# Prefix and own tiles of a gated recurrent layer reordered: key blocks in pairs, square roots one slot later, gate blocks copied by VectorE with one gelu for each tile, factors one slot ahead

## The chip, the cores and the metric

The kernel runs as one program on the 8 cores of one Trainium2 chip, each core on its own quarter of one of the two sequences. The metric is the device time of the slowest core, in microseconds, median over runs. TensorE is called PE below, VectorE DVE, ScalarE ACT, GpSimd POOL and SyncE SP.

## The reference

What is computed, cut to what matters here (the cross-attention and the feed-forward part follow and are not touched):

```python
h = rms_norm(x, mix_norm_g)
z = h @ w_in                                    # 1024 -> 4 x 512
lru_x, lru_gate, conf_a, conf_b = split(z)
lru_x = causal_dwconv(lru_x, lru_conv_w, lru_conv_b)        # 4 taps
r = sigmoid(lru_x @ w_a + b_a); i = sigmoid(lru_x @ w_x + b_x)   # 8 heads of 64
a = exp(-8 * r * softplus(-lam)); u = sqrt(1 - a*a) * (i * lru_x)
h_t = a_t * h_(t-1) + u_t                       # scan over positions
y_lru = h_t * gelu(lru_gate)
c = causal_dwconv(conf_a * sigmoid(conf_b), conf_conv_w, conf_conv_b)   # 31 taps
c = silu(layer_norm(c))
x = x + concat(y_lru, c) @ w_out
x = x + attention(rms_norm(x), k and v from rms_norm(mem))   # 256 memory tokens
x = x + (gelu(dwconv3(g)) * u) @ w_down
```

## The kernel before, in words

A core owns 2048 positions. The recurrence needs the state at their start, so the core first runs the recurrent branch alone over a prefix of 6112 positions, and then over its own 2080. Channels lie on the partitions, positions along the free dimension. The 512 channels are 4 blocks of 128.

**Tiles and slots.** The prefix is 12 tiles (t = 0 to 11; eleven of 512 positions, one of 480), the own part 5 tiles of 416 positions (t = 12 to 16). Each tile has 4 slots, one for each channel block j, so a slot is n = 4t + j, with 68 slots and a few behind them that only drain. All engines walk through the slots in the same order, each with its own program (`pe_lru`, `act_lru`, `dve_lru`, `pool_lru`), and meet on semaphores. No scheduler moves anything: the order is what the functions write out, helped by four small tables, KVS (in which slots the key and value blocks run), SQB (in which slots ScalarE takes square roots), SCN (in which slots VectorE scans) and ZU/CU (which semaphore frees each PSUM bank).

**What PE does in slot n.** The x block of w_in (`pe_z "x"`, 8 matmuls), in own tiles also the b block; the 4-tap convolution of the slot before (`pe_conv4`, 4 matmuls against diagonal matrices D4, and one for the bias); in own tiles the a block; the two gate matmuls of slot n-2 (`pe_gates`, lines 452 and 456, into PSUM banks 6 and 7, one bank each). So a slot is 15 matmuls in the prefix and 31 in an own tile. In slot j = 0 comes the Gram matrix of the next tile (`pe_gram`, line 391, 32 small matmuls), whose diagonal gives the norms, in slot j = 2 the spreading of the finished norm factors over the partitions (`pe_factors`, line 402). Both write PSUM bank 0. In slot j = 1 of the tile after an own tile the four gelu gate blocks of the whole tile run last (`pe_z "g"`, 32 matmuls): here these are called the g blocks. The z blocks x, b, a and g share two PSUM banks (`zbank`) in turn.

**Keys and values.** 8 key blocks of 128 rows and 4 value blocks of 128x512 are computed in the prefix, two blocks in slot j = 3 of tiles 4 to 9, behind the gates, all in PSUM bank 0. ScalarE copies each out (lines 560 and 563) before the next may start, and before the next Gram matrix.

**What ScalarE does in slot n.** A copy of the convolution (line 542, even slots; VectorE line 668 has the odd ones), in own tiles the tanh of the b block (line 550), then four passes for slot n-2: tanh (507), tanh (510), exp (513), exp (516). Then the copy of the factors (527) in slot j = 2, the copies of the key and value blocks, and the square root (569) over all four blocks of a tile; it takes two prefix tiles at a time in slots 9, 17, 25, 33 and 41 and then one tile at a time. In own tiles four gelus (579) read the g blocks out of PSUM, and these gelus free the banks. Square root, gelu and exp each bring a table load (ACT_TABLE_LOAD).

**What VectorE does in slot n.** The squares for the next tile's norm (593, 595, in slot j = 1), the product of slot n-3 (633), the copy or scaling of the x block (657 in the prefix, 660 in own tiles), the odd convolution copies (668), the product of the a block with the tanh (683), and at last the scans of SCN: a product (606), the scan (620), and in own tiles the product with the gelu (626). Prefix scans run 10 slots behind, two in each of slots 48 to 52, and 6 slots behind from then on.

**What GpSimd does.** It issues nearly all loads, finishes the norm factors (`pool_rs`, lines 696 and 699), carries three columns from tile to tile (707), scales w_in (720), and multiplies the x tile of the next own tile by its factors, 8 products of 128x416 (line 740, slot j = 2). PE waits for these 8 at the start of each own tile. Behind them it issues the load of a later x tile.

**Start and end.** In `pool_setup` the first loads go out in the order x tile 0, w_in, x tile 1, BD (gate weights), lcbrow (convolution bias), memory, x tile 2, and the 16 diagonal matrices D4 are built (line 266). PE needs D4, BD and lcbrow before slot 0. After slot 73 DVE and POOL build the 124 diagonal matrices of the 31-tap convolution (lines 905 and 810), and that convolution opens the next stage.

## Time and profile before

| what | us |
|---|---|
| median of 3 runs (lowest, highest) | 1538.98 (1538.09, 1618.65) |
| the profiled execution, its own time | 1538.81 |
| its span, slowest core (core 5) | 1537.3 |
| spans of the 8 cores | 1532.7 to 1537.3 |
| PE, DVE, ACT, POOL busy in the span | 1308.3, 897.6, 660.2, 262.1 |
| mean granted PE clock of the cores | 0.936 to 0.942 |

The profiled execution is 0.17 us from the median of the runs. All 8 cores lie within 5 us of each other, and the two dies' medians are 1535.5 and 1536.0, so core 5 stands for the program. The stage that the change touches is the first 558 us. "Granted clock" is the share of PE's full clock of 2.4 GHz; half of it is 1.2 GHz. In the rows, "R", "WS", "X" and "xsreg" are large regions of on-chip memory that hold many named tiles, and "ps" is PSUM.

### The profile page before, as it was taken

How to read it: one execution, taken by the hardware profiler on the slowest of the kernel's cores; microseconds unless marked ns; L12 is line 12 of the kernel's file. 1: busy time of each engine (PE TensorE's matmuls, PEld its weight loads, DVE VectorE, ACT ScalarE, POOL GpSimd, SP SyncE). 2: the span in 40 equal slices, each digit the busy share in tenths (PEclk: the TensorE clock that was granted, in tenths of full speed). 3: DMA queues.
4: the chain of work that ended last, by engine and by line, in shares of the span. 5: the costliest groups of instructions: out<-in, count | busy, mean ns of one | idle time of the engine just before them, and what ended most of it. 6: DMA issues, size and time to landing. Idle time of an engine off the chain costs nothing.

```text
span 1537.3 us, 24416 instructions; the slowest of 8 cores (1532.7 to 1537.3 us)
## 1 busy us (share of the span) xinstructions
PE 1308.3 (85%) x7756; PEld 717.7 (47%) x7756; DVE 897.6 (58%) x1611; ACT 660.2 (43%) x1092; POOL 262.1 (17%) x458
## 2 busy tenths in 40 slices
PE   3978779677686759999779978899999999999894
PEld 2544334334343325555445544545555555555453
DVE  3476466854443583445456665866666666666665
ACT  0767675844434613224445543333333333333432
POOL 4222136531232060000000002101010010100011
PEclk9998898988888979999989999999999999999997
DMA  8656721110110067004400001403205050500015
GB/s 135 100 88 89 110 42 37 23 23 1 23 23 1 1 183 146 1 0 67 71 2 2 1 1 15 69 1 43 41 2 82 1 82 1 68 16 1 31 59 132
DMA packets 36684, 69.71 MB, mean 45 GB/s; under 512 B 1616, under 2 KB 27344, under 8 KB 34384
## 3 DMA queue, kind: packets, MB, share of 16 engines
q0 software_dynamic: 30416, 51.19, 22.0%
q1 hardware_dynamic: 6144, 16.95, 3.8%
q8 instruction: 67, 1.10, 0.3%
q14 instruction: 57, 0.47, 0.1%
HBM read 110.93 MB, written 8.39 MB: 78 GB/s over the span
## 4 chain that ended last, share of the span: by engine, by line
PE 63%; DVE 10%; ACT 10%; issue 9%; POOL 4%; DMA 2%; DVEq 1%; ACTq 0%; POOLq 0%
PE ps L219 57%; POOL R L740 2%; PE ps L391 2%; DMA R<-lcbrow 2%; DVE R L1473 1%; PE ps L989 1%; ACT R L1426 1%; ACT X L569 1%; DVE R L1476 1%; DVE R L1486 1%; ACT R L1432 1%; ACT X L513 1%; PE ps L452 1%; POOL WS L810 1%; DVE R L1210 1%
## 5 line engine op out<-in xcount | busy, mean ns | idle before, releaser
L219 PE MATMUL ps<-R,WS 128*128 128x410 bf16 (+2 forms) x3584 | 697.1, 349 | 91.8 <-POOL R L740 27.2
L219 PEld LDWEIGHTS ps<-R,WS 128*128 128x128 bf16 x3584 | 351.0, 100 | 405.4 <-issue 153.8
L219 PE MATMUL ps<-WS 128*128 128x410 bf16 x1388 | 254.0, 339 | 13.9 <-POOL WS L810 13.8
L219 PEld LDWEIGHTS ps<-WS 128*128 128x128 bf16 x1388 | 136.1, 98 | 122.7 <-issue 17.8
L1423 ACT ACTIVATE R<-ps 128x410 f32<-128x410 f32 x120 | 61.4, 512 | 297.1 <-PE ps L219 295.9
L1473 DVE SCALAR_TENSOR_TENSOR R<-R,pvs 128x410 f32<-128x410 f32 x120 | 77.4, 645 | 154.8 <-ACT R L1426 149.6
L1494 DVE TENSOR_TENSOR X<-ps,X 128x410 f32<-128x410 f32 x240 | 128.9, 576 | 2.8 <-DVE X L1494 0.9
L219 PE MATMUL ps<-R 128*128 128x512 bf16 (+3 forms) x424 | 105.6, 366 | 11.3 <-DVE R L1263 5.3
L1303 POOL COPY R<-R 128x2 f32<-128x2 f32 x96 | 22.2, 232 | 395.7 <-ACT R L1423 395.7
L1476 DVE SCALAR_TENSOR_TENSOR R<-R,pvs 128x410 f32<-128x410 f32 x120 | 77.5, 646 | 13.9 <-DVE R L1473 1.8
L1432 ACT ACTIVATE R<-R 128x410 f32<-128x410 f32 x120 | 65.2, 544 | 42.3 <-DVE R L1476 42.3
L1426 ACT ACTIVATE R<-ps,pvs 128x410 f32<-128x410 f32 x120 | 82.6, 688 | 0.0
L1486 DVE TENSOR_TENSOR R<-R,ps 128x410 bf16<-128x410 f32 x120 | 69.0, 575 | 18.0 <-ACT R L1432 9.0
L507 ACT ACTIVATE X<-ps,sm 128x512 f32<-128x512 f32 (+2 forms) x68 | 44.9, 660 | 65.6 <-PE ps L452 65.4
L219 PE MATMUL ps<-xsreg,WS 128*128 128x416 bf16 (+2 forms) x256 | 60.3, 388 | 12.0 <-POOL xsreg L740 7.2
L219 PEld LDWEIGHTS ps<-R 128*128 128x128 bf16 x424 | 39.5, 99 | 62.5 <-issue 29.6
L707 POOL COPY R<-R 128x3 bf16<-128x3 bf16 x64 | 16.1, 252 | 288.0 <-PE ps L219 287.9
L657 DVE TENSOR_TENSOR R<-ps,R 128x512 bf16<-128x512 f32 (+1 forms) x48 | 32.9, 685 | 47.5 <-PE ps L219 47.5
L620 DVE TENSOR_TENSOR_SCAN R<-X,R 128x512 f32<-128x512 f32 (+1 forms) x36 | 56.5, 1570 | 6.2 <-DVE X L606 6.2
L633 DVE SCALAR_TENSOR_TENSOR X<-X,ps 128x512 f32<-128x512 f32 (+2 forms) x68 | 43.8, 644 | 25.1 <-ACT X L510 25.1
L516 ACT ACTIVATE X<-X,sm 128x512 f32<-128x512 f32 (+2 forms) x68 | 53.6, 788 | 6.3
L606 DVE TENSOR_TENSOR X<-X 128x512 f32<-128x512 f32 (+2 forms) x68 | 47.0, 691 | 10.8 <-ACT X L569 10.8
(183 smaller groups left out, 1536.3 us busy)
## 6 DMA issues: line engine op xcount, KB each, us to landing
WS<-w_up POOLq DMA_DIRECT2D x24, 512.0 KB, 11.8
X<-xor SPq DMA_DIRECT2D x5, 1640.0 KB, 20.7
R<-xpt POOLq DMA_DIRECT2D x8, 1024.0 KB, 10.7
y<-X SPq DMA_DIRECT2D x8, 820.0 KB, 6.1
WS<-w_down POOLq DMA_DIRECT2D x6, 1024.0 KB, 21.1
WS<-w_in POOLq DMA_DIRECT2D x8, 512.0 KB, 14.4
xsreg<-xpt POOLq DMA_DIRECT2D x4, 1024.0 KB, 10.8
WS<-w_kv POOLq DMA_DIRECT2D x8, 512.0 KB, 14.8
```

The lines of the kernel that those rows point to most:

```text
L219: ins = h.matmul(out, l, r, start=(i == 0), stop=(i == len(pairs) - 1))
L507: h.activation(out=om_[:, 0:W], in_=PS[6][:, 0:W], func=AF.Tanh, scale=0.5, bias=SM(S_HBA, j)).then_inc(tr_done, 1)
L516: h.activation(out=om_[:, 0:W], in_=om_[:, 0:W], func=AF.Exp, scale=SM(S_CLA, j), bias=SM(S_CLA, j)).then_inc(om_done, 1)
L606: h.tensor_tensor(out=u_[:, 0:W], in0=u_[:, 0:W], in1=om_[:, 0:W], op=ALU.mult).then_inc(u_done, 1)
L620: h.tensor_tensor_scan(out=hb[:, 0:W], data0=a_[:, 0:W], data1=u_[:, 0:W], initial=init, op0=ALU.mult, op1=ALU.add).then_inc(scan_done, 1)
L1423: h.activation(out=graw_of(gi, wi, c)[:, 2:2 + WC], in_=PS[n % 2][:, 0:WC], func=AF.Copy).then_inc(gr_done, 1)
L1426: h.activation(out=acc[c], in_=PS[n % 2][:, 0:WC], func=AF.Identity, scale=P("fcw", 48 + hc), bias=P("fcb", hc)).then_inc(tap2, 1)
L1432: h.activation(out=acc[c], in_=acc[c], func=AF.Gelu_apprx_tanh).then_inc(fgelu, 1)
L1473: h.scalar_tensor_tensor(out=a_, in0=g_[:, 0:WC], scalar=P("fcw", hc), in1=a_, op0=ALU.mult, op1=ALU.add).then_inc(tap0, 1)
L1476: h.scalar_tensor_tensor(out=a_, in0=g_[:, 1:1 + WC], scalar=P("fcw", 24 + hc), in1=a_, op0=ALU.mult, op1=ALU.add).then_inc(tap1, 1)
L1486: h.tensor_tensor(out=hd[:, c, :], in0=acc[c], in1=PS[2 + n % 2][:, 0:WC], op=ALU.mult).then_inc(hid_done, 1)
L1494: h.tensor_tensor(out=XT[wi][:, nb, :], in0=PS[5 + u % 3][:, 0:WC], in1=XT[wi][:, nb, :], op=ALU.add).then_inc(xadd3, 1)
```

## The change

PE: the g blocks stand ahead of the gates in their slot, and so do the key and value blocks; the factors of the next tile run in slot j = 1 of own tiles. There are now 8 key and value pieces instead of 12, one in slot j = 3 of each of tiles 4 to 11: two key blocks fill the two halves of bank 0, and one copy takes both out. ScalarE: the square roots over two tiles move from slot 8m+9 to 8m+10, behind the factors; the four gelus become one of 1664 columns in place. VectorE: it copies the four g blocks out of PSUM at the end of its slot and so frees the banks; the scans of the prefix run 11 slots behind; of the 8 products that scale the first own tile it does 4. GpSimd: the first factors (`pool_rs(h, 0)`) stand ahead of D4, and the loads of the memory and of x tile 2 behind D4; lcbrow and BD are loaded ahead of x tile 1.

```diff
...
             load_x(h, 0)
             load_w(h, WIN, w_in, 512, 0, d_wina)
+            h.dma_start(out=lcbrow[:], in_=lcbd).then_inc(d_lcb, 16)
+            h.dma_start(out=BD[:], in_=bdd).then_inc(d_bd, 16)
             load_x(h, 1)
-            h.dma_start(out=BD[:], in_=bdd).then_inc(d_bd, 16)
-            h.dma_start(out=lcbrow[:], in_=lcbd).then_inc(d_lcb, 16)
             h.memset(ones_s[:], 1.0 / 512.0).then_inc(pool_init, 1)
             h.memset(ones1[:], 1.0).then_inc(pool_init, 1)
             h.memset(neghT[:], -0.5).then_inc(pool_init, 1)
             h.memset(ss[:], 1.0).then_inc(pool_init, 1)
             h.memset(rs[:], 1.0).then_inc(pool_init, 1)
             h.memset(zx[:, :, 0:3], 0.0).then_inc(pool_lrus, 1)
-            h.dma_start(out=mixreg[:, 0:2048], in_=memd).then_inc(d_mem, 16)
-            load_x(h, 2)
+            h.wait_ge(pool_init, 6)
+            pool_rs(h, 0)
             h.wait_ge(dve_setup.sem, 2)
             h.wait_ge(d_pv, 16)
             for kk in range(16):
                 h.tensor_scalar(out=D4[:, kk, :], in0=identf[:], scalar1=P("lcw", kk), scalar2=None,
                                 op0=ALU.mult).then_inc(pool_d4, 1)
-            h.wait_ge(pool_init, 6)
+            h.dma_start(out=mixreg[:, 0:2048], in_=memd).then_inc(d_mem, 16)
+            load_x(h, 2)
...
-                    ZU.append((gelu_done, n - 5 + q - 4 * NPT + 1))
+                    ZU.append((gc_done, n - 5 + q - 4 * NPT + 1))
...
         for m in range(5):
-            SQB[8 * m + 9] = [2 * m, 2 * m + 1]
+            SQB[8 * m + 10] = [2 * m, 2 * m + 1]
         for t in range(10, NT):
             SQB[4 * t + 5] = [t]
 
         SCN = {}
         for s in range(N):
-            SCN.setdefault(s + 10 if s < 38 else 48 + (s - 38) // 2 if s < 48 else s + 6, []).append(s)
+            SCN.setdefault(s + 11 if s < 38 else 49 + (s - 38) // 2 if s < 48 else s + 6, []).append(s)
 
 
         KVS = {}
-        for i in range(12):
-            KVS.setdefault(4 * (4 + i // 2) + 3, []).append(i)
+        for i in range(8):
+            KVS.setdefault(4 * (4 + i) + 3, []).append(i)
+
+        FJ = lambda t: 1 if t >= NPT else 2
...
-            if i < 8:
-                mm_group(h, PS[0][:, 0:256], [(WK[:, k, i * 128:(i + 1) * 128], mT[:, k, :])
-                                              for k in range(8)]).then_inc(kv_mm, 1)
+            if i < 4:
+                mm_group(h, PS[0][:, 0:256], [(WK[:, k, 2 * i * 128:(2 * i + 1) * 128], mT[:, k, :]) for k in range(8)])
+                mm_group(h, PS[0][:, 256:512], [(WK[:, k, (2 * i + 1) * 128:(2 * i + 2) * 128], mT[:, k, :])
+                                                for k in range(8)]).then_inc(kv_mm, 1)
             else:
-                mc, nh = (i - 8) // 2, (i - 8) % 2
+                mc, nh = (i - 4) // 2, (i - 4) % 2
                 mm_group(h, PS[0][:, :], [(mT[:, k, mc * 128:(mc + 1) * 128], WV[:, k, nh * 512:(nh + 1) * 512])
                                           for k in range(8)]).then_inc(kv_mm, 1)
...
-                    h.wait_ge(hn_done, 8 * (t - NPT + 1))
+                    h.wait_ge(hn_done, hn_n(t))
+                    h.wait_ge(hnd_done, hnd_n(t))
...
                     pe_conv4(h, n - 1)
                 if own:
                     pe_z(h, "a", n, 1024 + j * 128)
+                if j == 1 and t - 1 >= NPT:
+                    for q in range(4):
+                        pe_z(h, "g", n - 5 + q, 512 + q * 128)
+                for i in KVS.get(n, []):
+                    pe_kv(h, i, n)
                 if 0 <= n - 2 < N:
                     pe_gates(h, n - 2)
                 if n == 12:
                     pe_factors(h, None)
                 if j == 0 and t + 1 < NT:
                     pe_gram(h, t + 1)
-                if j == 2 and t + 1 < NT:
+                if j == FJ(t) and t + 1 < NT:
                     pe_factors(h, t + 1)
                 if n == 11:
                     pe_gram(h, None)
-                for i in KVS.get(n, []):
-                    pe_kv(h, i, n)
-                if j == 1 and t - 1 >= NPT:
-                    for q in range(4):
-                        pe_z(h, "g", n - 5 + q, 512 + q * 128)
...
-                if j == 2 and t + 1 < NT:
+                if j == FJ(t) and t + 1 < NT:
                     act_factors(h, t + 1)
                 for i in KVS.get(n, []):
                     h.wait_ge(kv_mm, i + 1)
-                    if i < 8:
-                        h.activation(out=kT[:, i, :], in_=PS[0][:, 0:256], func=AF.Copy).then_inc(kv_a, 1)
+                    if i < 4:
+                        h.activation(out=kT[:, 2 * i:2 * i + 2, :].rearrange("p k n -> p (k n)"), in_=PS[0][:, :],
+                                     func=AF.Copy).then_inc(kv_a, 1)
                     else:
-                        mc, nh = (i - 8) // 2, (i - 8) % 2
+                        mc, nh = (i - 4) // 2, (i - 4) % 2
...
                 for ts in SQB.get(n, []):
@@ -569,15 +577,9 @@
                     h.activation(out=om4_of(ts)[:, :, 0:W], in_=om4_of(ts)[:, :, 0:W], func=AF.Sqrt,
                                  scale=SM(S_NHM2, mi), bias=SM(S_HM2, mi)).then_inc(sq2_done, 1)
                 if j == 1 and t - 1 >= NPT:
-                    W = WT[t - 1]
-                    for q in range(4):
-                        m = n - 5 + q
-                        u = zu_of["g", m]
-                        h.wait_ge(z_mm, u + 1)
-                        if m >= 4 * NPT + 4:
-                            h.wait_ge(mixl_done, m - 4 * NPT - 3)
-                        h.activation(out=gsb[:, q, 0:W], in_=zbank(u)[:, 0:W],
-                                     func=AF.Gelu_apprx_tanh).then_inc(gelu_done, 1)
+                    h.wait_ge(gc_done, 4 * (t - NPT))
+                    h.activation(out=gsb[:, :, 0:416], in_=gsb[:, :, 0:416],
+                                 func=AF.Gelu_apprx_tanh).then_inc(gelu_done, 1)
...
-                h.wait_ge(gelu_done, 4 * o + j + 1)
+                h.wait_ge(gelu_done, o + 1)
...
                 for s in SCN.get(n, []):
                     dve_scan(h, s)
+                if j == 2 and NPT <= t + 1 < NT and len(DVE_K(t + 1)) > 0:
+                    norm_x(h, t + 1, DVE_K(t + 1), hnd_done)
+                if j == 1 and t - 1 >= NPT and n < N + 2:
+
+                    for q in range(4):
+                        m = n - 5 + q
+                        u = zu_of["g", m]
+                        h.wait_ge(z_mm, u + 1)
+                        if m >= 4 * NPT + 4:
+                            h.wait_ge(mixl_done, m - 4 * NPT - 3)
+                        h.tensor_copy(out=gsb[:, q, 0:416], in_=zbank(u)[:, 0:416]).then_inc(gc_done, 1)
...
+        POOL_K = lambda t: range(4) if t == NPT else range(8)
+        DVE_K = lambda t: range(4, 8) if t == NPT else range(0)
+        hn_n = lambda t: sum(len(POOL_K(i)) for i in range(NPT, t + 1))
+        hnd_n = lambda t: sum(len(DVE_K(i)) for i in range(NPT, t + 1))
+
+        def norm_x(h, t, ks, done):
+            x = xt(t)
+            h.wait_ge(rsb_done, SQ_N(t))
+            for k in ks:
+                h.tensor_tensor(out=x[:, k, :], in0=x[:, k, :], in1=rsb[t % 2][:, 0:416], op=ALU.mult).then_inc(done, 1)
...
-            if t == 10:
-                h.wait_ge(kv_mm, 12)
+            if t == 11:
+                h.wait_ge(kv_mm, 8)
                 h.memset(cinb[:, :, 0:30], 0.0).then_inc(pool_lrus, 1)
...
-            pool_rs(h, 0)
             for n in range(max(SCN) + 1):
                 t, j = n // 4, n % 4
...
                 if j == 2 and NPT <= t + 1 < NT:
-                    x = xt(t + 1)
-                    h.wait_ge(rsb_done, SQ_N(t + 1))
-                    for k in range(8):
-                        h.tensor_tensor(out=x[:, k, :], in0=x[:, k, :], in1=rsb[(t + 1) % 2][:, 0:416],
-                                        op=ALU.mult).then_inc(hn_done, 1)
+                    norm_x(h, t + 1, POOL_K(t + 1), hn_done)
...
-            h.wait_ge(gelu_done, 20)
+            h.wait_ge(gc_done, 20)
...
```

On GpSimd, at the start of the program (ss and rs are the sums and the factors, TENSOR_SCALAR on identf builds D4, memt is the memory), before:

```order
L258 MEMSET ss 128x8
L259 MEMSET rs 128x8
L260 MEMSET R 128x4x3
L261 DMA R<-memt 128x2048
L242 DMA xsreg<-xpt 128x4096
L266 TENSOR_SCALAR R<-identf,pvs 128x128 x16
L696 TENSOR_SCALAR rs<-ss 128x4
L699 TENSOR_TENSOR rs<-rs,neghT 128x4
```

and now:

```order
L259 MEMSET ss 128x8
L260 MEMSET rs 128x8
L261 MEMSET R 128x4x3
L709 TENSOR_SCALAR rs<-ss 128x4
L712 TENSOR_TENSOR rs<-rs,neghT 128x4
L267 TENSOR_SCALAR R<-identf,pvs 128x128 x16
L269 DMA R<-memt 128x2048
L243 DMA xsreg<-xpt 128x4096
```

The factors moved ahead of the 16 diagonal matrices, and two loads behind them.

On PE, in slots 57 and 58 of own tile 14 (R,WS x32 are the g blocks of tile 13, R,BD the gates, identf,rs the factors), before:

```order
L219 MATMUL ps<-xsreg,WS 128x416 x8
L452 MATMUL ps<-R,BD 128x416
L456 MATMUL ps<-R,BD 128x416
L219 MATMUL ps<-R,WS 128x416 x32
L219 MATMUL ps<-xsreg,WS 128x416 x16
L219 MATMUL ps<-R 128x416 x4
L219 MATMUL ps<-ones,R 128x416
L219 MATMUL ps<-xsreg,WS 128x416 x8
L452 MATMUL ps<-R,BD 128x416
L456 MATMUL ps<-R,BD 128x416
L402 MATMUL ps<-identf,rs 128x104 x4
```

and now:

```order
L220 MATMUL ps<-xsreg,WS 128x416 x8
L220 MATMUL ps<-R,WS 128x416 x32
L457 MATMUL ps<-R,BD 128x416
L461 MATMUL ps<-R,BD 128x416
L406 MATMUL ps<-identf,rs 128x104 x4
L220 MATMUL ps<-xsreg,WS 128x416 x16
```

The g blocks went ahead of the gates, and the factors are a slot earlier.

On ScalarE, at the same place (X,sm 128x4x416 is the square root, ps to WS x4 and WS to WS the gelu), before:

```order
L513 ACTIVATE X<-X,sm 128x416
L516 ACTIVATE X<-X,sm 128x416
L569 ACTIVATE X<-X,sm 128x4x416
L579 ACTIVATE WS<-ps 128x416 x4
L550 ACTIVATE WS<-ps 128x416
```

and now:

```order
L519 ACTIVATE X<-X,sm 128x416
L522 ACTIVATE X<-X,sm 128x416
L534 ACTIVATE R<-ps 128x416
L577 ACTIVATE X<-X,sm 128x4x416
L581 ACTIVATE WS<-WS 128x1664
L557 ACTIVATE WS<-ps 128x416
```

The factors' copy (534) now precedes the square root, and one gelu stands for four.

## Rows read from the trace of the kernel before

**Rows 1.** Busy time by stretch (us, PE, PEld, DVE, ACT, POOL, PEclk, DMA).

```profile
94.44:310.62 216.18, 173.94 (x982) 85.29 (x982) 145.49 (x184) 145.64 (x198) 81.57 (x87) 0.90 0.37 59
310.62:395.89 85.27, 64.17 (x360) 33.75 (x361) 44.39 (x60) 38.85 (x57) 23.62 (x29) 0.88 0.06 11
395.89:491.55 95.66, 70.91 (x393) 37.00 (x394) 38.03 (x58) 41.64 (x62) 23.02 (x31) 0.86 0.10 18
491.55:558.35 66.80, 41.50 (x198) 20.25 (x198) 39.00 (x70) 31.41 (x45) 13.72 (x32) 0.83 0.08 27
```

**Rows 2.** Waits of PE from 0 to 560 us (total, times, longest).

```profile
PE ps L219 <- POOL R L740: 27.2, 4, 10.4
PE ps L219 <- ACT WS L579: 22.8, 5, 4.8
PE ps L452 <- ACT X L507: 15.3, 5, 3.3
PE ps L219 <- ACT R L560: 7.9, 4, 2.5
```

**Rows 3.** Timeline of start and end of the touched part (start, us, instruction, [idle before]).

```profile
7.03 9.30 POOL L266 TENSOR_SCALAR R<-identf,pvs 128x128 bf16<-128x128 f32 x16
...
24.22 1.04 POOL L699 TENSOR_TENSOR rs<-rs,neghT 128x4 f32<-128x4 f32 x1
...
28.73 3.57 PE L219 MATMUL ps<-R,WS 128*128 128x512 bf16 x8 [1.28 <-DMA R<-lcbrow]
...
544.82 16.98 POOL L810 TENSOR_SCALAR WS<-identf,pvs 128x128 bf16<-128x128 f32 x40 [47.08 <-PE ps L219]
...
550.72 21.36 DVE L905 TENSOR_SCALAR WS<-identf,pvs 128x128 bf16<-128x128 f32 x84 [0.18 <-DVE R L626]
```

**Rows 4.** Timeline of PE and ACT in prefix tiles 4 and 5 (slots 16 to 24).

```profile
111.88 1.95 PE L391 MATMUL ps<-xsreg 128*128 128x128 bf16 x32
...
113.67 1.89 PE L219 MATMUL ps<-R,WS 128*128 128x512 bf16 x8
...
120.27 1.28 ACT L569 ACT_TABLE_LOAD   x1
121.57 4.08 ACT L569 ACTIVATE X<-X,sm 128x2048 f32<-128x2048 f32 x2
...
127.79 0.58 PE L452 MATMUL ps<-R,BD 128*128 128x512 bf16 x1 [3.26 <-ACT X L507]
...
130.82 1.87 PE L219 MATMUL ps<-R,WS 128*128 128x256 bf16 x8 [1.87 <-ACT R L527]
...
133.98 1.87 PE L219 MATMUL ps<-R,WS 128*128 128x256 bf16 x8 [1.29 <-ACT R L560]
...
139.80 1.95 PE L391 MATMUL ps<-R 128*128 128x128 bf16 x32
...
162.37 1.95 PE L391 MATMUL ps<-R 128*128 128x128 bf16 x32
```

**Rows 5.** Timeline of own tile 15 (slots 61 to 64).

```profile
459.14 2.98 PE L219 MATMUL ps<-xsreg,WS 128*128 128x416 bf16 x16
...
463.21 1.77 ACT L569 ACTIVATE X<-X,sm 128x1664 f32<-128x1664 f32 x1
465.00 1.28 ACT L579 ACT_TABLE_LOAD   x1
...
466.96 5.24 PE L219 MATMUL ps<-xsreg,WS 128*128 128x416 bf16 x16 [4.84 <-ACT WS L579]
...
482.36 8.93 POOL L740 TENSOR_TENSOR R<-R 128x416 bf16<-128x416 bf16 x8 [6.04 <-ACT R L527]
...
491.55 4.89 PE L219 MATMUL ps<-R,WS 128*128 128x416 bf16 x16 [7.15 <-POOL R L740]
```

**Rows 6.** Durations on DVE by line, whole span (min/median/max ns).

```profile
L606 DVE TENSOR_TENSOR X<-X x68: 579/681/1483, 77.8 to 547.7; 128x512 f32<-128x512 f32 x44, 128x416 f32<-128x416 f32 x20, 128x480 f32<-128x480 f32 x4
L660 DVE CAST R<-ps x20: 579/587/594, 313.7 to 526.4; 128x416 bf16<-128x416 f32 x20
```

8 lines of the change are left out of this document (5 added, 3 removed).

## The prediction

> **What bounds the kernel now.** I read first the busy time by stretch, then PE's waits, then the timeline at the places where the waits are long. The stretches [rows 1] show that up to 558 us PE has holes: from 94 to 311 us (prefix tiles 3 to 11) it is busy 173.94 of 216.18 us, in own tiles 12 and 13 64.17 of 85.27, in tiles 14 and 15 70.91 of 95.66, at a granted clock of 0.86 to 0.90. DVE is at 67% in the prefix and 40% in tiles 14 and 15. No engine is full: the chains between them set the time, and PE is the place where they all show. PE's waits [rows 2] name them: 27.2 us in four waits on GpSimd's product of x with the factors (a fifth stands in a row of its own, for the tile in the other buffer), 22.8 us in five waits on the gelu (almost 5 each), 15.3 us in five waits on the tanh of line 507, 7.9 us on the copy of a key block.
>
> The timeline shows how each arises. In the prefix [rows 4] ACT needs 1.28 + 4.08 + 1.28 = 6.64 us for a pair of square roots with the table loads on both sides. PE waits 3.26 us for PSUM bank 6, then 1.87 us before the first key block (the factors' copy stands behind the square root on ACT), then 1.29 us between the two key blocks. After these waits the clock is at 1.2 GHz: 8 matmuls of 256 columns take 1.87 us, twice their full-speed time. Tile 4 so takes 139.80 - 111.88 = 27.9 us, tile 5 22.6 us. In an own tile [rows 5] PE issues two g blocks (16 matmuls, 2.98 us), waits 4.84 us for square root (1.77), table load (1.28) and first gelu, and later 7.15 us for POOL's 8 products (8.93 us), after which 16 matmuls take 4.89 us instead of 2.98. Tiles 14 and 15 together take 95.66 us [rows 1], 47.8 each.
>
> **The work of PE in a tile.** A matmul of 416 columns is 2.98 / 16 = 0.186 us [rows 5], less at its overlapped start: 31 of them make a slot of 5.7 us. A prefix slot is 15 matmuls of about 0.23 us (1.89 / 8, rows 4) = 3.45 us. A Gram matrix costs 113.67 - 111.88 = 1.8 us, the factors I put at 0.9 (a quarter of the Gram's matmuls, in a slower type), the g blocks at 6.0 (2 x 2.98), a pair of key blocks at 1.8. Every other estimate below is laid out by hand along the program order with these.
>
> **Start: +6 us.** POOL built D4 from 7.03 to 16.3 us, while it waited for nothing else; the first factors came out at 25.3 us and PE began slot 0 at 28.73 [rows 3]. Now D4 stands behind the factors: 25.3 + 9.30 = 34.6, and PE waits for D4, so it starts about 6 us later. The same kind of instruction costs 16.98 / 40 = 0.42 us later in the program [rows 3], which would make 6.8 for 16: the bounds are +3.5 and +6, and I take the instruction's own row. The load of lcbrow, whose landing gave the last 1.28 us of wait, comes earlier and so gives nothing. x tile 2, issued some 28 us later than now because it stands behind D4, has some 20 us (four slots and more) until its Gram matrix and seems hidden; if it isn't, a few us more.
>
> **Prefix: -24 us.** KV work is the same (key pairs still 16 matmuls), but spread over 8 tiles. A tile without square root: 4 x 3.45 + 1.8 + 0.9 + 1.8 = 18.3 us against 22.6 in tile 5. The wait between two blocks is gone, and the factors' copy ends about 3.5 us after the gates, when PE is still in x and convolution of the next slot. A tile with square roots: ACT now does gates, factors' copy, then the roots. With PE's Gram at 0, the gates of slot 2 end at 8.7, ACT's four passes at 11.4, copy 11.9, roots 17.3 (1.28 + 4.08), convolution copy 17.9, table 19.1, the two tanh 20.3. PE reaches the gates of the next slot 0 at 17.8 and waits about 2; the key copy is out at 22.6, so the Gram waits another 1.7: 22.6 us against 27.9 in tile 4. Tile 3 stays at 17.4. Tiles 4 to 9: 3 x (22.6 + 18.3) = 122.7, plus 1.4 where GpSimd's scaling of w_in holds up the factors. Tiles 10 and 11 now carry value blocks: 22.6 + 20.6 = 43.2, which includes that own tile 12's scaling is shared by POOL and DVE. Sum 184.7 against 216.18 [rows 1], that is -31.5; tile 2, whose memory Gram waited for the roots in the same way, gives -3. Against this I set half-clock time after the new, shorter waits: five places of about 2 us (8 slow matmuls of 512 columns cost some 1.7 more), +10. Net -24. Bounds: -34 with no half clock; -5 if the stall is only moved (below).
>
> **Sharing the products of tile 12.** POOL needs 8.93 us for 8 [rows 5]. DVE in place of four: a DVE op on 416 columns is 0.58 us [rows 6], so 2.3 us beside POOL's 4.5. But while POOL runs them, DVE's products of line 606 reach 1.48 us instead of 0.58 [rows 6], so four could cost 4 to 6. Either way they end near POOL's four, and I count 4 us gained, inside the 20.6 above; bounds 0 and 4.5.
> The Trainium skill (GPSIMD Engine Reference, Specifications) says that GpSimd's interfaces to SBUF are shared with VectorE and that instructions with two SBUF inputs contend. The trace agrees by its 1.48 against 0.58. If the two took strict turns, sharing would gain nothing, and the gain in the sum would be 4 us smaller.
>
> **Own tiles 14 and 15: -17 us.** DVE's copy of a g block costs 0.59 us by line 660 [rows 6]. In slot 1 DVE ends the a block's product 0.7 us after PE's a block, then a scan with its two products (2.5 us), then the first copy is out at +3.8. PE has issued g0 and g1 by +3.0, so it waits about 0.9 instead of 4.84, and g is done at +7, gates +7.4. From there ACT: four passes to 2.7, factors' copy 3.3, roots with load 6.3, gelu load 7.6, gelu of 1664 columns 9.4 (1.77 like the root of the same size, rows 5), tanh of slot 2's b block 9.9. PE does factors (0.9) and slot 2 (5.7), then needs the bank that this tanh frees: it waits 2.5 to 3 us. DVE, behind the same tanh and slowed by POOL, holds the a block of slot 3 about 1 us. POOL's products start behind slot 2's convolution at +5.4 and end at +14.3, when PE, at slot 3's end, is at +17.5: the wait of 7.15 and the slow start are gone. Sum for a tile: 4 x 5.7 + 1.8 + 0.9 + 6.0 = 31.5 of work, 0.9 + 2.7 + 1.3 + 0.5 of waits, and 1 to 2 of half clock: 38 to 39 against 47.8, so -9 a tile, and -17 for the two with rounding down. The next x load is issued at about +15 and lands 8 us later, just as its Gram matrix needs it. Bounds: -22, and -6 if the scan ahead of the copies and the later tanh cost twice what I lay out.
>
> **Own tiles 12 and 13: -8 us.** The same gain in tile 13, but two scans stand in each of slots 49 to 53 (before 48 to 52), so DVE is about 7 us a slot and slot 53 has both scans ahead of the copies: g2 waits 2.7 instead of 0.9. I lay out 75 us against 85.27 [rows 1], and take 77. Bounds -2 to -11.
>
> **Tile 16 and the tail: 0.** The g blocks of tile 16 now precede the last gates, which costs 9 us before the last roots, and the last four scans wait for one gelu behind all four copies. I get the last mixing product 1 to 2 us later than now, after 3 us saved in slots 64 to 67 and a slow start less. But DVE's diagonal matrices, which start at 550.72 and then run beside POOL's until 561.8 [rows 3], would run alone. Bounds -4 to +4.
>
> **Sum.** +6 - 24 - 17 - 8 + 0 = -43 on the span of 1537.3. The profiled execution's own time is 1538.81, 1.5 above its span and 0.2 below the median; so 1538.8 - 43 = 1496 us.
>
> **Rivals.** (1) *The prefix stall is only moved.* The key copy and the roots now lie between the same Gram matrices, and each wait brings the half clock back. For it: the roots' 6.64 us remain on ACT, and ACT is busy 145.64 us of what would be 195. Against it: the copy of the factors no longer waits. Prefix -5 instead of -24: 1515, within 2%. (2) *The gain in own tiles is halved*, because every g block now passes DVE behind its scan and ACT gets its gates 6 us later in slot 1. Own tiles -12 instead of -25: 1509. (3) *Slower.* The clock. In place of one long wait PE has four short ones in each own tile, and in the prefix one more place with a wait. If these leave PE at 1.2 GHz for most of slots 48 to 68, a tile's 31.5 us of work becomes 63, with its waits 66 against 47.8: +18 in each of tiles 13 to 15, +54, against -19 in prefix and start: 1574. It decides from the point at which waits of 1 to 3 us do what 7.15 us does now [rows 5]; the waits of 1 to 2 us on DVE in tile 12 did not stop the stretch from running at 0.88 [rows 1]. (4) *It doesn't do what it says* at the start: that the reordering of the loads brings w_in earlier and with it everything. It would give 1490; but w_in has only x tile 0 ahead of it, as before.
>
> **Chances.** Forecast 0.72, rival 1 0.12, rival 2 0.10, rival 3 0.03, rival 4 0.03. A change of 2% (31 us), to 1508, is about what a measurement of this kernel tells from none. The forecast's own range, 1478 to 1512, holds it some 9 times in 10; with rival 1 the range goes to 1519. Faster by over 2%: 0.72 x 0.93 + 0.10 x 0.4 + 0.03 = 0.74; slower by over 2%: 0.03; the rest, 0.23, lies within.
>
> **What would show it.** In the new profile: POOL's D4 from 25 to about 34 us and the first x block of PE behind it; the Gram matrices of the prefix 18 to 23 us apart, without a wait between key halves; PE waits on POOL's products only ahead of tile 12; in each own tile short waits on DVE's copies and one of 2 to 3 us on the tanh of line 557; own tiles 37 to 40 us apart. The prediction is wrong if the Gram matrices after roots still lie 27 us apart, if the granted clock from 310 us on falls below 0.8, or if slot 0 starts before 32 us.

## The result and the profile after

| | before | after |
|---|---|---|
| median of the runs (2 before, 3 after), us | 1538.5 | 1501.8 |
| profiled execution, its own time | 1538.81 | 1501.77 |
| its span (core 5 before, core 1 after) | 1537.3 | 1500.2 |

The ratio of the times is 0.976 with a 95% interval of 0.974 to 0.979: faster by 2.4%. The forecast was 1496.0. The medians here and below leave out executions in which one die ran at a lower clock; of e_prefix below that leaves one run, so it has no interval.

The busy time by stretch of the kernel after, cut at the same places of the program as [rows 1] (columns: stretch and its length, busy time of PE, weight loads, DVE, ACT and POOL with their instructions, granted clock, DMA share, GB/s). The cuts are the starts of slot 0, of the Gram matrix in slot 12 (tile 3), of slots 48, 56 and 64, and of the long convolution:

```profile
0.00:33.40 33.40, 5.62 (x41) 5.15 (x42) 7.81 (x37) 2.09 (x3) 15.95 (x36) 0.78 0.71 107
33.40:95.78 62.38, 56.08 (x326) 28.94 (x327) 27.74 (x41) 41.84 (x58) 14.47 (x31) 0.91 0.81 117
95.78:294.47 198.69, 174.30 (x981) 91.33 (x982) 152.58 (x186) 143.79 (x192) 78.53 (x82) 0.92 0.42 66
294.47:368.46 73.99, 61.31 (x361) 32.77 (x362) 46.70 (x64) 37.04 (x53) 23.15 (x31) 0.93 0.09 16
368.46:445.17 76.71, 63.79 (x394) 35.06 (x392) 42.96 (x68) 40.47 (x56) 22.10 (x29) 0.98 0.10 20
445.17:520.14 74.97, 40.80 (x199) 19.82 (x197) 44.10 (x83) 33.02 (x43) 23.45 (x48) 0.80 0.04 13
520.14:1500.20 980.06, 892.49 (x5460) 504.90 (x5460) 590.66 (x1160) 358.32 (x669) 81.94 (x200) 0.97 0.24 43
```

Stage by stage the change of 37.1 us in the span comes out so. The last column but one sets the medians of the 8 cores against each other, each stage measured on every core of the two profiles; it is surer than two single cores.

| stage | before | after | change | change of the medians of 8 cores | forecast |
|---|---|---|---|---|---|
| to slot 0 | 28.73 | 33.40 | +4.7 | +5.6 | +6 |
| slot 0 to slot 48 | 281.89 | 261.07 | -20.8 | -21.6 | -24 |
| own tiles 12, 13 | 85.27 | 73.99 | -11.3 | -11.3 | -8 |
| own tiles 14, 15 | 95.66 | 76.71 | -19.0 | -18.5 | -17 |
| tile 16 to the long convolution | 66.80 | 74.97 | +8.2 | +8.8 | 0 |
| the rest | 978.95 | 980.06 | +1.1 | +0.5 | 0 |

The sixth row of the stretches is the odd one: in it PE is busy 40.80 of 74.97 us at a granted clock of 0.80, where tiles 14 and 15 run at 0.98. PE's waits up to 560 us, against [rows 2] (engine and line waited for, total us, times, longest):

```profile
PE ps L220 <- DVE WS L925: 23.1, 1, 23.1
PE ps L220 <- ACT WS L557: 13.2, 5, 3.5
PE ps L220 <- DVE WS L699: 11.9, 5, 5.9
...
PE ps L220 <- POOL R L267: 7.6, 1, 7.6
```

The waits on POOL's products (27.2 us) and on the gelu (22.8 us) have left the head of the list. Where the gelu held a bank, DVE's copy (line 699) now does, 5 times for 11.9 us; the tanh behind the single gelu (line 557) holds PE 5 times for 13.2 us; D4 (line 267) holds slot 0 for 7.6 us. The longest wait is the one before the long convolution: 23.1 us up to DVE's diagonal matrices, which themselves are only its last 4.9 us; the rest is the chain from the last gates over roots and scans, shown below.

The timeline at the start of after, which answers to [rows 3] (start, duration, engine, line, operation, out<-in, count, idle time ahead and its releaser):

```profile
22.58 1.04 POOL L712 TENSOR_TENSOR rs<-rs,neghT 128x4 f32<-128x4 f32 x1
23.64 9.30 POOL L267 TENSOR_SCALAR R<-identf,pvs 128x128 bf16<-128x128 f32 x16
...
23.77 2.04 PE L406 MATMUL ps<-identf,rs 128*128 128x128 f32 x8 [8.49 <-POOL rs L712]
...
33.40 3.57 PE L220 MATMUL ps<-R,WS 128*128 128x512 bf16 x8 [7.59 <-POOL R L267]
```

PE's rows of tile 4 in after, from its first Gram matrix to the next tile's, against [rows 4] (line 395 is a Gram matrix, 457 and 461 the gates):

```profile
115.47 1.95 PE L395 MATMUL ps<-xsreg 128*128 128x128 bf16 x32
...
135.62 0.38 PE L457 MATMUL ps<-R,BD 128*128 128x512 bf16 x1 [2.31 <-ACT X L513]
...
138.28 3.57 PE L395 MATMUL ps<-R 128*128 128x128 bf16 x32 [1.72 <-ACT R L567]
...
158.26 1.95 PE L395 MATMUL ps<-R 128*128 128x128 bf16 x32
```

The tile with roots takes 138.28 - 115.47 = 22.8 us (22.6 laid out), with waits of 2.31 and 1.72 at the two places named. But the second wait is followed by a Gram matrix at 1.2 GHz, 3.57 us where it takes 1.95 at 2.4 GHz, and that falls into the next tile, which takes 20.0 us (to 158.26) instead of the 18.3 laid out. Tiles 10 and 11, which now carry value blocks, run from the first of these two Gram matrices to slot 48 at 294.47:

```profile
245.79 1.94 PE L395 MATMUL ps<-xsreg 128*120 128x120 bf16 x32
...
271.18 2.79 PE L395 MATMUL ps<-R 128*104 128x104 bf16 x32 [1.71 <-ACT R L571]
```

They take 25.4 + 23.3 = 48.7 us.

PE in own tile 15, slots 61 to 63, with the waits on the copy, the tanh and DVE's cast that the forecast named; the wait of 7.15 us on POOL [rows 5] is gone:

```profile
423.42 2.97 PE L220 MATMUL ps<-xsreg,WS 128*128 128x416 bf16 x16 [1.12 <-DVE WS L699]
...
436.21 2.97 PE L220 MATMUL ps<-R,WS 128*128 128x416 bf16 x16 [2.94 <-ACT WS L557]
...
441.90 2.78 PE L220 MATMUL ps<-R,WS 128*128 128x416 bf16 x8 [1.73 <-DVE R L662]
```

PE, DVE and ACT at the end of the own tiles in after (slot 66 to the convolution); this is where the forecast missed:

```profile
473.55 4.27 PE L220 MATMUL ps<-R,WS 128*128 128x416 bf16 x16 [3.47 <-ACT WS L557]
...
481.76 1.08 DVE L622 TENSOR_TENSOR_SCAN WS<-X,WS 128x416 f32<-128x416 f32 x1 [0.24 <-DVE X L608]
...
482.07 2.97 PE L220 MATMUL ps<-R,WS 128*128 128x416 bf16 x16
...
485.34 1.08 DVE L622 TENSOR_TENSOR_SCAN WS<-X,WS 128x416 f32<-128x416 f32 x1 [0.24 <-DVE X L608]
...
488.43 1.08 DVE L622 TENSOR_TENSOR_SCAN WS<-X,WS 128x416 f32<-128x416 f32 x1 [0.24 <-DVE X L608]
...
490.20 1.08 DVE L699 COPY WS<-ps 128x416 f32<-128x416 f32 x2
490.93 5.70 PE L220 MATMUL ps<-R,WS 128*128 128x416 bf16 x16 [5.88 <-DVE WS L699]
...
496.43 0.48 PE L457 MATMUL ps<-R,BD 128*128 128x416 bf16 x1
...
500.98 1.77 ACT L577 ACTIVATE X<-X,sm 128x1664 f32<-128x1664 f32 x1
...
504.06 1.59 ACT L581 ACTIVATE WS<-WS 128x1664 f32<-128x1664 f32 x1
...
515.24 16.99 DVE L925 TENSOR_SCALAR WS<-identf,pvs 128x128 bf16<-128x128 f32 x84 [0.18 <-DVE R L628]
```

Slots 68 and 69 have no x or a block, so PE comes to the first two g blocks of tile 16 at 482.07, while DVE is still at the scan of slot 67 (481.76) and has those of slots 68 and 69 ahead of its copies, with no hole of over 0.3 us. The first copy starts at 490.20: PE stands for 5.88 us and then runs 16 matmuls at 1.2 GHz, 5.70 us instead of 2.97. The last gates, on which the last roots, the last scans and the diagonal matrices wait, start 14.4 us after the g blocks. In before they had to wait for DVE's copy of the convolution only, 4.4 us after the start of slot 68, and the g blocks stood behind them:

```profile
528.91 0.87 PE L219 MATMUL ps<-R 128*128 128x416 bf16 x4
...
533.26 0.51 PE L452 MATMUL ps<-R,BD 128*128 128x416 bf16 x1 [2.62 <-DVE R L668]
```

### The profile page after: what moved, and what is told of

It reads as the page before. It is cut to its first block, busy times and chain, and to the rows that moved or that the text cites. A ratio compares the mean times of both kernels' runs of the same rounds, so it can differ in the third digit from the quotient of the medians.

```text
span 1500.2 us, 24419 instructions; the slowest of 8 cores (1496.4 to 1500.2 us)
## 1 busy us (share of the span) xinstructions
PE 1294.4 (86%) x7756; PEld 718.0 (48%) x7756; DVE 912.5 (61%) x1635; ACT 656.6 (44%) x1073; POOL 259.6 (17%) x454
## 3 DMA queue, kind: packets, MB, share of 16 engines
q0 software_dynamic: 30416, 51.19, 22.8%
## 4 chain that ended last, share of the span: by engine, by line
PE 64%; DVE 14%; issue 9%; ACT 9%; POOL 2%; DMA 1%; DVEq 1%; ACTq 0%; POOLq 0%
PE ps L220 56%; PE ps L395 2%; DVE R L1493 2%; ACT R L1446 1%; DVE R L1496 1%; DVE WS L622 1%; DVE X L608 1%; PE ps L1009 1%; DMA WS<-w_in 1%; DVE R L1506 1%; ACT R L1452 1%; PE ps L457 1%; PE ps L406 1%; ACT WS L1175 1%; DVE X L1521 1%
## 5 line engine op out<-in xcount | busy, mean ns | idle before, releaser
L220 PE MATMUL ps<-R,WS 128*128 128x410 bf16 (+2 forms) x3584 | 684.2, 345 | 68.6 <-DVE X L1514 14.3
L220 PEld LDWEIGHTS ps<-R,WS 128*128 128x128 bf16 x3584 | 346.7, 99 | 373.5 <-issue 119.2
L220 PE MATMUL ps<-WS 128*128 128x410 bf16 x1388 | 254.2, 339 | 23.2 <-DVE WS L925 23.1
L1496 DVE SCALAR_TENSOR_TENSOR R<-R,pvs 128x410 f32<-128x410 f32 x120 | 77.5, 646 | 13.2 <-DVE R L1493 0.9
L513 ACT ACTIVATE X<-ps,sm 128x512 f32<-128x512 f32 (+2 forms) x68 | 44.8, 659 | 91.1 <-PE ps L457 90.4
L1506 DVE TENSOR_TENSOR R<-R,ps 128x410 bf16<-128x410 f32 x120 | 69.0, 575 | 17.4 <-ACT R L1452 9.0
L608 DVE TENSOR_TENSOR X<-X 128x512 f32<-128x512 f32 (+2 forms) x68 | 52.5, 772 | 17.1 <-ACT X L577 17.1
L220 PE MATMUL ps<-xsreg,WS 128*128 128x416 bf16 (+2 forms) x256 | 54.5, 360 | 6.6 <-ACT WS L557 2.9
L549 ACT ACTIVATE R<-ps 128x512 bf16<-128x512 f32 (+2 forms) x34 | 19.3, 568 | 77.5 <-PE ps L220 77.5
## 6 DMA issues: line engine op xcount, KB each, us to landing
WS<-w_up POOLq DMA_DIRECT2D x24, 512.0 KB, 11.9
WS<-w_in POOLq DMA_DIRECT2D x8, 512.0 KB, 14.6
```

The source lines that it names most:

```text
L220: ins = h.matmul(out, l, r, start=(i == 0), stop=(i == len(pairs) - 1))
L513: h.activation(out=om_[:, 0:W], in_=PS[6][:, 0:W], func=AF.Tanh, scale=0.5, bias=SM(S_HBA, j)).then_inc(tr_done, 1)
L608: h.tensor_tensor(out=u_[:, 0:W], in0=u_[:, 0:W], in1=om_[:, 0:W], op=ALU.mult).then_inc(u_done, 1)
L1496: h.scalar_tensor_tensor(out=a_, in0=g_[:, 1:1 + WC], scalar=P("fcw", 24 + hc), in1=a_, op0=ALU.mult, op1=ALU.add).then_inc(tap1, 1)
L1506: h.tensor_tensor(out=hd[:, c, :], in0=acc[c], in1=PS[2 + n % 2][:, 0:WC], op=ALU.mult).then_inc(hid_done, 1)
```

## The experiments

Each kernel is the one after, with the edit shown, unless it is said to start from before. "Slot 0", "slot 48" and "convolution" are the times in the profile at which PE starts these. In each cell the first figure is of the slowest core, the second the median of the 8 cores. The total is the median of the runs, the ratio that to runs of before made beside them: these took 1538.6 us with e_start, e_prefix, e_own and e_order, 1539.4 with e_tail, e_nocopy, e_fj2 and e_both2, and 1541.0 with e_roots, e_kvlast, e_noshare and e_diag.

Times between two marks are surer than totals: from the start of the convolution on the instructions of PE are the same in all kernels, and this part took 974 to 984 us. How sure they are, equal code shows. Up to slot 48 after, e_order, e_tail, e_nocopy and e_fj2 are the same, and their medians of 8 cores are 259.0 to 260.7 us; behind slot 48 after, e_start, e_roots, e_kvlast and e_noshare are the same, with 224.2 to 227.4.

| kernel | slot 0 | slot 0 to 48 | slot 48 to convolution | total | ratio to before, 95% |
|---|---|---|---|---|---|
| before | 28.7 / 28.6 | 281.9 / 280.7 | 247.7 / 247.6 | 1538.5 | |
| after | 33.4 / 34.2 | 261.1 / 259.1 | 225.7 / 226.6 | 1501.8 | 0.974 to 0.979 |
| e_start | 26.2 / 26.3 | 259.0 / 257.6 | 226.6 / 224.2 | 1492.3 | 0.968 to 0.972 |
| e_prefix | 28.3 / 28.0 | 263.3 / 262.3 | 248.2 / 248.2 | 1520.1 | one run |
| e_own | 27.9 / 27.9 | 277.8 / 277.5 | 226.1 / 226.1 | 1515.1 | 0.983 to 0.986 |
| e_order | 34.6 / 34.4 | 259.4 / 259.1 | 207.3 / 205.6 | 1483.1 | 0.962 to 0.966 |
| e_tail | 34.3 / 34.2 | 258.8 / 259.0 | 217.4 / 216.6 | 1493.9 | 0.969 to 0.973 |
| e_nocopy | 33.5 / 34.1 | 261.1 / 259.9 | 226.6 / 223.1 | 1495.9 | 0.970 to 0.974 |
| e_fj2 | 35.0 / 34.3 | 260.9 / 260.7 | 250.0 / 249.7 | 1528.6 | 0.990 to 0.994 |
| e_roots | 34.4 / 34.5 | 263.2 / 261.9 | 228.4 / 225.5 | 1508.5 | 0.971 to 0.984 |
| e_kvlast | 35.6 / 34.8 | 259.5 / 259.7 | 226.1 / 226.1 | 1505.9 | 0.972 to 0.980 |
| e_noshare | 34.8 / 34.8 | 263.3 / 263.2 | 227.4 / 227.4 | 1507.5 | 0.971 to 0.983 |
| e_both2 | 25.9 / 26.1 | 258.4 / 257.5 | 204.1 / 204.7 | 1474.0 | 0.956 to 0.959 |
| e_diag | 27.1 / 26.8 | 259.3 / 257.0 | 200.4 / 200.9 | 1470.9 | 0.949 to 0.957 |

**e_start: D4 and the loads ahead of the first factors again** (lcbrow and BD stay ahead of x tile 1).

```diff
+            h.dma_start(out=mixreg[:, 0:2048], in_=memd).then_inc(d_mem, 16)
+            load_x(h, 2)
...
-            h.wait_ge(pool_init, 6)
-            pool_rs(h, 0)
```

> The changed kernel with one part undone: GpSimd builds D4 ahead of the first factors again and issues the loads of the memory and of x tile 2 ahead of D4; lcbrow and BD stay ahead of x tile 1. Theory (D4 behind the factors is what PE waits for at slot 0, 7.59 us): the first x block starts 6 to 7.5 us earlier, near 26 us, and the kernel takes 1502.6 - 6.5 = 1496 us. Rival (the early loads compete with w_in and x tile 0, which landed 1.6 us earlier on this profile): slot 0 starts near 28.5 us and the kernel takes 1498 us. Rival (the time is given back at the first wait in the prefix): 1502 us with slot 12 at the same time.

Slot 0 starts 7.2 us earlier (7.9 by the medians) and the total falls by 9.5. PE's and POOL's rows of e_start:

```profile
23.19 1.04 POOL L712 TENSOR_TENSOR rs<-rs,neghT 128x4 f32<-128x4 f32 x1
24.38 2.04 PE L406 MATMUL ps<-identf,rs 128*128 128x128 f32 x8 [8.09 <-POOL rs L712]
26.22 3.62 PE L220 MATMUL ps<-R,WS 128*128 128x512 bf16 x8
```

Slot 0 now follows the factors at once, 1.8 us behind the start of their matmuls; in after it is 9.6 us behind them, in before 3.3 (the wait for lcbrow, which the earlier load removes). So D4 behind the factors costs 6.3 us against before and 7.8 against what the earlier load of lcbrow would have given. Nothing is bought with it: slots 0 to 48 take no longer in e_start.

**e_prefix and e_own: the two halves of the change, each alone on before** (both without the new start). e_prefix has the key and value pieces, the roots at 8m+10 and the scans; e_own has the g blocks, the copies, the one gelu, the factors in slot 1 and the shared products.

```diff
-            SQB[8 * m + 9] = [2 * m, 2 * m + 1]
+            SQB[8 * m + 10] = [2 * m, 2 * m + 1]
```

(e_prefix, one of its lines; e_own is after with this line and the key and value pieces set back.)

> The kernel before with the prefix part alone: key blocks in pairs, one key or value piece in slot 3 of tiles 4 to 11 ahead of the gates, roots in slot 8m+10 behind the factors, prefix scans one slot later. Own tiles and start as before. Theory (the parts are separate): slots 12 to 48 take about 199 us instead of 216, tile 2 gives 3 more, so 1539 - 20 = 1519 us. Rival (the scans that now reach into slot 53 meet the gelus that free the banks): tile 13 loses 2 to 4 us, 1522 us. Rival (the prefix gain needs the start of the new kernel): under 10 us, 1530 us.

> The kernel before with the own-tile part alone: g blocks ahead of the gates and copied by VectorE, one gelu a tile, factors in slot 1 of own tiles, products of tile 12 shared. Prefix and start as before. Theory: tiles 12 and 13 give 11 us, 14 and 15 give 19, the last tile with the tail costs 8: 1539 - 22 = 1517 us. Rival (tile 12 gains through the value blocks and the later scans of the new prefix, not by the shared products): tiles 12 and 13 give 6, 1522 us.

By the medians of the cores, e_prefix takes 18.4 us off slots 0 to 48 and nothing off the rest; e_own takes 21.5 off the own tiles and 3.2 off the prefix, where the first own tile's products lie. The halves add up: 18.4 + 3.2 = 21.6 against 21.6 in after, 21.5 against 21.0. Neither needs the other.

**e_order: the g blocks behind gates and factors again; DVE still copies them.**

```diff
-                if j == 1 and t - 1 >= NPT:
-                    for q in range(4):
-                        pe_z(h, "g", n - 5 + q, 512 + q * 128)
...
                 if n == 11:
                     pe_gram(h, None)
+                if j == 1 and t - 1 >= NPT:
+                    for q in range(4):
+                        pe_z(h, "g", n - 5 + q, 512 + q * 128)
```

> The changed kernel with the g blocks behind the gates and the factors again, in every own tile; VectorE still copies them and one gelu follows. Theory (what is left in an own tile is ScalarE's chain: its gates come 6 us later because the g blocks stand ahead of them, and so the tanh that PE waits for 2.9 us; and in the last tile this delay stands ahead of the last roots): the waits on the tanh go, 4 x 3 us, and the last tile with the tail falls from 75 to 66 us: 1502.6 - 20 = 1483 us. Rival (the gelu waits for the copies anyway, and so does the tanh behind it): waits stay, only the tail gives 5 us: 1498 us. Rival (VectorE's place for the copies, behind its scan, sets the tail): 1502 us.

The own tiles and the tail become 18.4 us shorter (21.0 by the medians). PE's waits of e_order, over the same 560 us as above:

```profile
PE ps L220 <- DVE WS L925: 20.8, 1, 20.8
...
PE ps L220 <- DVE WS L699: 4.7, 3, 2.7
...
PE ps L220 <- ACT WS L557: 0.9, 1, 0.9
```

The waits on the copy fall from 11.9 to 4.7 us, those on the tanh from 13.2 to 0.9. With gates and factors first, ACT gets its passes some 6 us earlier in slot 1 (the four g blocks are 2 x 2.97), so roots, table loads and gelu are done when slot 2 needs the bank; and the scan ahead of DVE's copies is done by the time PE comes to the g blocks. The copy is good; its place in the order took back as much as it could give, as e_nocopy below shows.

**e_tail: slot 69 alone as before** (its g blocks behind the last gates, four gelus from PSUM).

```diff
-                if j == 1 and t - 1 >= NPT:
+                if j == 1 and t - 1 >= NPT and n < N:
...
+                if n == N + 1:
+                    for q in range(4):
+                        pe_z(h, "g", n - 5 + q, 512 + q * 128)
```

> The changed kernel with the last tile alone as before: in slot 69 the g blocks stand behind the last gates and ScalarE's four gelus read them from PSUM; nothing else changes, tiles 12 to 15 keep copies and one gelu. Theory (the +8 us of the last tile come from g blocks and copies ahead of the last gates, roots and scans): the stretch from slot 64 to the convolution falls from 75 to 66 to 67 us, 1494 us in all. Rival (the tail is long because slots 64 to 67 wait for the tanh of tile 15's chain): it stays at 73 us or more, 1501 us.

Slot 48 to the convolution is 8.2 us shorter (10.0 by the medians); the tail had grown by 8.2 (8.8). PE at the end of e_tail (line 588 is the gelu of this kernel):

```profile
493.48 2.97 PE L220 MATMUL ps<-R,WS 128*128 128x416 bf16 x16 [3.42 <-ACT WS L588]
```

The wait of 3.42 us on the gelu stands behind the last gates here, where it costs nothing; the convolution follows at 510.55.

**e_nocopy: e_order with the gelus reading PSUM, without DVE's copies.**

```diff
-                    h.wait_ge(gc_done, 4 * (t - NPT))
-                    h.activation(out=gsb[:, :, 0:416], in_=gsb[:, :, 0:416],
-                                 func=AF.Gelu_apprx_tanh).then_inc(gelu_done, 1)
+                    for q in range(4):
...
+                        h.activation(out=gsb[:, q, 0:416], in_=zbank(u)[:, 0:416],
+                                     func=AF.Gelu_apprx_tanh).then_inc(gelu_done, 1)
```

> The changed kernel without VectorE's copies: g blocks behind gates and factors, four gelus read PSUM and free the banks, as before; factors stay in slot 1. It differs from the run with g blocks behind gates (1483.1 us) only in who empties the banks. Theory (the copies are worth the 4.84 us wait and its half clock, 6 to 7 us in each of 5 places): 1483 + 33 = 1515 us. Rival (most of the own-tile gain is the earlier factors): 1483 + 15 = 1498 us.

Against e_order the stretch grows by 19.2 us (17.5 by the medians) and the total by 12.8; some 6 us of the difference lie in the identical code behind the convolution's start and are not explained. The total is so nearer to the rival's 1498 than to the 1515 that was expected. The gelu is back as the wait, with half clock behind it (PE in slot 57 of e_nocopy, where 16 matmuls take 5.38 us):

```profile
396.31 5.38 PE L220 MATMUL ps<-R,WS 128*128 128x416 bf16 x16 [3.96 <-ACT WS L586]
```

Set beside after, this says: over the whole stretch, copies with the g blocks ahead of the gates (225.7; 226.6 by the medians) are worth no more than no copies and the old order (226.6; 223.1). Where they gain and lose stands under e_fj2.

**e_fj2: the factors in slot 2 everywhere.**

```diff
-        FJ = lambda t: 1 if t >= NPT else 2
+        FJ = lambda t: 2
```

> The changed kernel with the factors of own tiles back in slot 2. Theory (the earlier factors are what removes the 7.15 us wait on GpSimd's products): ScalarE copies the factors about 9 us later, the products end about 8 us later than PE's slot 3, so tiles 13 to 15 each get a wait of 4 to 7 us on line 740's products again and 1 to 2 us of half clock: 1502.6 + 20 = 1522 us. Rival (the waits on the tanh already give the products time): +6 us, 1509 us.

The stretch grows by 24.3 us (23.1 by the medians), more than the whole own-tile part had gained (21.0), and POOL's products are back (PE's waits of e_fj2, and one of them at the start of tile 15):

```profile
PE ps L220 <- POOL R L725: 17.2, 3, 7.3
```

```profile
424.50 5.59 PE L220 MATMUL ps<-R,WS 128*128 128x416 bf16 x16 [7.29 <-POOL R L725]
```

The parts of the stretch, medians of the 8 cores, show who earns what where:

| kernel | tiles 12, 13 | tiles 14, 15 | tile 16 to convolution |
|---|---|---|---|
| before | 85.3 | 95.3 | 67.0 |
| e_fj2 (copies and g blocks ahead, factors late) | 83.2 | 90.4 | 76.0 |
| e_nocopy (factors early, no copies) | 75.7 | 82.2 | 65.3 |
| after (both) | 74.0 | 76.8 | 75.8 |
| e_order (both, g blocks behind) | 70.0 | 70.5 | 64.4 |

So the factors a slot ahead carry most of the gain in the tiles: 13.1 of 18.5 us in tiles 14 and 15. The copies and the one gelu, in the order in which they stand, add 1.7 and 5.4 us to it in tiles 12 to 15 and lose 10.5 at the end.

**e_roots: the roots back in slot 8m+9.**

```diff
-            SQB[8 * m + 10] = [2 * m, 2 * m + 1]
+            SQB[8 * m + 9] = [2 * m, 2 * m + 1]
```

> The changed kernel with the square roots of the prefix back in slot 8m+9, ahead of the next tile's factors; scans stay 11 slots behind, keys stay paired and one piece a tile. Theory (the roots' place is worth about half of the prefix gain, because the factors' copy then waits 6.6 us and the key piece behind it): the tiles with roots take 25 to 26 us instead of 22.8, slots 12 to 48 some 210 us instead of 198.7, the kernel 1502.6 + 12 = 1514 us. Rival (the gain is all in the key pieces, one a tile): +3 us, 1505 us.

The prefix is only 2.1 us longer (2.8 by the medians, and its shortest core takes longer than the longest of after); 12 were expected of the whole kernel, 3 by the rival. PE in tiles 4 and 5 of e_roots:

```profile
115.94 1.95 PE L395 MATMUL ps<-xsreg 128*128 128x128 bf16 x32
...
134.72 3.57 PE L220 MATMUL ps<-R,WS 128*128 128x256 bf16 x16 [6.15 <-ACT R L534]
143.28 1.95 PE L395 MATMUL ps<-R 128*128 128x128 bf16 x32
...
161.65 1.95 PE L395 MATMUL ps<-R 128*128 128x128 bf16 x32
```

With the roots ahead of the factors' copy there is one wait of 6.15 us in place of 2.31 + 1.72, and the tile takes 27.3 us; the tile behind it takes 18.4 instead of 20.0. In tiles 10 and 11 the old place is the better one: 46.1 us instead of 48.7. On the whole the place of the roots moves the stall and saves 2 to 3 us. The rest of the prefix's gain is in what after and e_roots have and e_own lacks: 277.8 - 263.2 = 14.6 us (15.6 by the medians). That is the key and value pieces, and with them the scans one slot later, which no run parts from them; the waits on the copy of a key block, 7.9 us in [rows 2], are none in e_roots, which speaks for the pieces.

**e_kvlast: the key and value pieces behind the gates.**

```diff
-                for i in KVS.get(n, []):
-                    pe_kv(h, i, n)
                 if 0 <= n - 2 < N:
                     pe_gates(h, n - 2)
...
+                for i in KVS.get(n, []):
+                    pe_kv(h, i, n)
```

> The changed kernel with the key and value pieces behind the gates in their slot again, nothing else. Theory (ahead of the gates the pieces fill the time in which PE would wait for bank 6, and they give ScalarE its gates later): with the roots behind the factors the pieces no longer wait, so their place matters little: within 3 us of 1502.6. Rival (the place ahead of the gates is what takes the wait of 3.3 us on the tanh down to 2.3): +1 us and half clock in each of 4 places, 1510 us.

Slots 0 to 48 take 259.5 us against 261.1 (259.7 against 259.1 by the medians): their place ahead of the gates gives nothing. What counts is then that they are spread, one piece a tile, or that one copy takes out both halves of the bank; no run tells these apart.

**e_noshare: POOL does all 8 products of tile 12.**

```diff
-        POOL_K = lambda t: range(4) if t == NPT else range(8)
-        DVE_K = lambda t: range(4, 8) if t == NPT else range(0)
+        POOL_K = lambda t: range(8)
+        DVE_K = lambda t: range(0)
```

> The changed kernel with all 8 products of tile 12 on GpSimd. Theory (they run in the shadow of the wait on VectorE's scaling of the last prefix block, since slot 48 started on VectorE's semaphore, not on the products): GpSimd's 8 products end 4.3 us later than its 4, and slot 48 starts 2 to 3 us later: 1505 us. Rival (VectorE's four products delay its own slot 47 by what they save): 1502.6 us. Rival (strict turns on the shared interface): 1502.6 us or less.

Slots 0 to 48 take 263.3 us, 2.2 more (4.1 by the medians). The surest measure is the stretch just around the products: from the Gram matrix of tile 12 to slot 48 after takes 23.3 us on all 8 cores, e_noshare 26.5 on 7 of 8, 3.2 more. The products of tile 12 in after:

```profile
288.73 4.44 DVE L725 TENSOR_TENSOR R<-R 128x416 bf16<-128x416 bf16 x4 [5.37 <-ACT R L534]
288.77 5.24 POOL L725 TENSOR_TENSOR R<-R 128x416 bf16<-128x416 bf16 x4 [7.98 <-ACT R L534]
```

and in e_noshare, with the wait of PE that they end:

```profile
289.28 8.42 POOL L725 TENSOR_TENSOR R<-R 128x416 bf16<-128x416 bf16 x8 [7.97 <-ACT R L534]
...
298.16 2.24 PE L220 MATMUL ps<-R,WS 128*128 128x416 bf16 x6 [4.95 <-POOL R L725]
```

Eight products alone take 8.42 us, 1.05 each; four on each engine take 5.24, 1.31 each on POOL. The products end 3.2 us sooner, and all of it reaches slot 48. The Trainium skill (GPSIMD Engine Reference, Specifications) says that GpSimd's interfaces to SBUF are shared with VectorE and that VectorE's instructions with two SBUF inputs contend. The trace agrees: DVE's first product, which starts 0.04 us before POOL's, takes 0.59 us, its other three 1.36 each, and POOL's start 1.3 us apart with one of DVE's between each two. Even so the split gains: one product on each engine every 1.3 us is less than the 2.1 of two on POOL. That strict turns would leave no gain, as the prediction had it, does not follow from these durations.

The totals of e_roots, e_kvlast and e_noshare belong to the runs beside which before took 1541.0 us; their stretches carry the verdicts.

**e_both2: e_start and e_order together; e_diag: e_both2 with the first tap row's 31 diagonal matrices built by POOL**, so that DVE builds none of what the convolution's first group waits for.

```diff
-        dg_pool = [(j, k) for j in range(4) for k in range(31) if k % 3 == 2]
-        dg_dve = [(j, k) for j in range(4) for k in range(31) if k % 3 != 2]
+        in_pool = lambda j, k: j == 0 or (j == 3 and k % 3 == 2)
+        dg_pool = [(j, k) for j in range(4) for k in range(31) if in_pool(j, k)]
+        dg_dve = [(j, k) for j in range(4) for k in range(31) if not in_pool(j, k)]
```

> The changed kernel with both repairs: D4 and all loads ahead of the first factors, and the g blocks behind gates and factors (VectorE still copies). Theory (both are independent places): 1502.6 - 10.3 - 19.5 = 1473 us. Rival (a part of the 10.3 us of the start came from other places and is lost where waits already vanished): 1476 us.

> The kernel with both repairs (1474.0 us) and one new thing: GpSimd, which is free 13 us earlier than VectorE, builds all 31 diagonal matrices of the convolution's first block, VectorE all of the second and third; 41 on GpSimd instead of 40. Theory (PE waits for 21 matrices of VectorE at the start of the convolution): the convolution starts 4 to 5 us earlier and the later blocks are ready in time: 1469.5 us. Rival (VectorE's total of 83 matrices sets the end of the first chunk anyway): 1474 us.

The two repairs add up: 1474.0, 28 us below after. In e_diag POOL starts its matrices 13 us ahead of DVE's:

```profile
470.16 19.99 POOL L831 TENSOR_SCALAR WS<-identf,pvs 128x128 bf16<-128x128 f32 x41 [39.61 <-PE ps L220]
...
483.25 17.01 DVE L926 TENSOR_SCALAR WS<-identf,pvs 128x128 bf16<-128x128 f32 x71 [0.18 <-DVE R L628]
486.84 13.45 PE L220 MATMUL ps<-WS 128*128 128x410 bf16 x62 [16.92 <-DVE WS L926]
```

The wait is put down to DVE, but the first group has no matrix of DVE's. The busy time of one stretch of e_diag counts POOL's instructions:

```profile
470.00:486.60 16.60, 0.00 (x0) 0.00 (x0) 13.88 (x24) 2.87 (x2) 16.44 (x31) 0.65 0.08 25
```

The 31st matrix, the last of the group, ends at about 486.6, and PE starts at 486.84: it waits for POOL, 3.6 us behind the last mixing product. Slot 48 to the convolution takes 200.4 us against 204.1 (200.9 against 204.7 by the medians), the total is 1470.9: 4.7% below before, some 2% below after, the best version found.

## Why the prediction was right, and where it was wrong

The time was 5.8 us above the forecast and inside the range. The step of the prediction that failed is the term of 0 for tile 16 and the tail, which measured +8.2 us with bounds of ±4. That the total came so near is in part luck: the prefix gave 3 us less than its term and the own tiles 5 us more than theirs. Step by step:

- **Start, +6: right.** Measured +4.7 to slot 0, of which -1.6 is an earlier landing of the first loads in this execution; from the factors on it is +6.3, and by the medians of the cores +5.6. That D4 would hold PE came as said (a wait of 7.6 us on line 267). e_start shows the cost whole.
- **Prefix, -24: 3 too much.** Tiles with roots took 22.8 (22.6), but the tiles behind them 20.0 to 21.1 instead of 18.3, and tiles 10 and 11 48.7 instead of 43.2. The time at 1.2 GHz was put at +10 for all, outside the tiles' own numbers; it falls on the Gram matrix behind the last wait, and so into every second tile. With tile 3 (19.7 instead of 17.4) the whole is 14 us above the 184.7 laid out, not 10. e_roots corrects the reason: moving the roots gave only 2 to 3 us; the key and value pieces, with the later scans, gave some 15. The working had the two together and could not tell them apart.
- **Sharing, 4 us: 3.2 by e_noshare.** The 1.48 us from which the prediction read the contention is a product of 480 columns; of 416 columns the longest of that line takes 1.01 in before.
- **Own tiles 14 and 15, -17: right in size** (-19.0). The waits came where laid out: 1.12 on the copy (0.9), 2.94 on the tanh (2.5 to 3), 1.73 on line 662 (1), none on POOL. Which edit earns it was not worked out: e_nocopy gives 13.1 us to the factors' slot and what goes with it, the copies add 5.4.
- **Tiles 12 and 13, -8: measured -11.3**, just past its bound of -11; the granted clock was 0.93, against 0.88 in [rows 1].
- **Tile 16 and the tail, 0: this is the step that failed.** It measured +8.2, with bounds of ±4. The last mixing product was to come 1 to 2 us later, counted from slot 64; it came 10.9 later (69.9 us instead of 59.0). Of its terms: slots 64 to 67 were to save 3 us, and the slow start beside them; together they saved 2.0 (37.4 to 35.3; 0.7 by the medians), as the wait on the tanh (3.47 us) and 1.2 GHz behind it came here too. The g blocks were to cost 9 us ahead of the last gates; they cost 14.4 where 2.6 us of wait stood before, 11.8 more. The last scans ended another 1.4 us later behind one gelu and beside POOL's matrices. Only the credit for undisturbed matrices of DVE came as laid out: 4.9 us from the first of them to the convolution, instead of 7.6. How the 9 us were reached the prediction does not show. The one copy that it lays out is out 3.8 us behind the start of the g blocks, in a tile in the middle, in which PE has 5.7 us of work a slot; in slots 68 and 69 PE has almost none, DVE is two scans behind it, and the first copy was out after 8.7 us. e_tail, which changes this slot alone, takes 8.2 us off.

Of the rivals, the first (a stall only moved) is true of the roots' place, and false of the prefix as a whole. The second (own-tile gain halved by ACT's late gates) is in the rows: e_order shows that this order cost 18.4 us against the gain that the copies make possible, about half of it in tiles 12 to 15. It did not show against before because the factors' slot outweighed it. The third (1.2 GHz throughout) did not come: the granted clock was 0.93 and 0.98 in own tiles 12 to 15. In the stretch of tile 16 it was 0.80, on five of the cores 0.76 or 0.77, where the prediction had named a clock below 0.8 behind 310 us as a sign against it; over the whole of 310 us to the convolution it was 0.90. The fourth (w_in earlier) did not either: slot 0 began later, at 33.40.

Open: why the code behind the convolution's start, the same in these kernels, took 974.0 us in e_nocopy, 980.1 in after and 984 in e_both2. On the 8 cores it was 973.7 to 975.3 in e_nocopy and 977.3 to 980.1 in after, so it is not the choice of the core. No run here changes that stage.

## What to carry to other kernels

When an edit frees a buffer sooner, look at what it was put in front of: in an in-order queue a block that only fills the next stage's buffer belongs behind the instruction that starts the long chain (gates to roots to scans), and here that choice alone was worth 18 us of 1500. Lay out the last tile on its own, with all instructions that stand ahead of each copy on its engine, and not as one more of the steady tiles. And where several edits share one gain, one run with each taken back says which carries it; here one line (the factors a slot ahead) made most of one half, and one stall that looked cured (the roots) had only moved. Read what an edit gives between the nearest marks and on all cores: on the slowest cores over the whole prefix the shared products seemed worth 2.2 us, between the last Gram matrix and slot 48 it was 3.2 on nearly every core.

## What the runs showed of the chip

- Waits of 2 to 4 us could cost up to 2.4 us more behind them. After 2.31 and 1.72 us PE's Gram matrix took 3.57 us instead of 1.95, after 3.96 us (e_nocopy) 16 matmuls of 416 columns took 5.38 instead of 2.97; yet after 2.94 us in after (436.21) they kept 2.97, and it was behind the next wait, of 1.73 us, that 8 matmuls took 2.78 instead of 1.58. In tiles 14 and 15 of after the granted clock was 0.98, against 0.86 before.
- Products of two SBUF tiles, 128x416, on DVE and POOL at once: DVE's first took 0.59 us, the other three 1.36; POOL's 1.31 instead of 1.05. POOL's started 1.3 us apart, with one of DVE's between each two.
- DVE's diagonal matrix of 128x128 took 0.20 us (16.99 / 84) with POOL's nearly done, and 0.25 beside them (21.36 / 84, [rows 3]).
- The gelu of 1664 columns took 1.59 us, less than the root of the same size (1.77), from which the forecast had taken it.
